# Unread products of a constant column in TensorE's waits between stages of a two-layer decoder trunk

### What does this kernel compute?

```python
for l in range(DEPTH):                                   # DEPTH = 2
    h = rms_norm(x, norm_mix_pre[l])
    p = h @ w_in[l]
    ...                                                  # three kinds of head groups
    mix = jnp.concatenate([y_dn, y_pool, y_swa], axis=-1) @ w_out[l]
    x = x + rms_norm(mix, norm_mix_post[l])
    h = rms_norm(x, norm_ffn_pre[l])
    f = conv_glu_ffn(h, ffn_w_up[l], ffn_conv_w[l], ffn_conv_b[l], ffn_w_down[l])
    x = x + rms_norm(f, norm_ffn_post[l])
```

### What does the change do?

A helper emits matmuls in float32 whose two operands are both the first column of `mhalf`, spread over 128 x 128. Eighteen stand at the program's beginning ahead of the wait for the identity and the parameters. At each turn but the first eight stand between the transposes of the two token halves, and six behind the second; at the first turn four stand behind the second. All write PSUM that a later transpose or product overwrites.

```diff
--- before.py
+++ after.py
@@ -1556,10 +1556,19 @@
                     if t == 1 and k % 2 == 1:
                         ins.then_inc(sem("h_turned"), 1)
 
+            def keep_clock(dst, count):
+
+                any_col = mhalf[:, 0:1].broadcast_to([P, P])
+                for _ in range(count):
+                    pe.matmul(dst, any_col, any_col, start=True, stop=True)
+
             def turn_two(l, f):
                 for t in range(TT):
                     for c in range(2):
                         turn_half(l, f, c, t)
+                    if t == 0 and (l > 0 or f > 0):
+                        keep_clock(turned(f, 0)[:, P:T], 8)
+                keep_clock(turned(f, 8)[:, 0:P], 4 if l == 0 and f == 0 else 6)
 
             def first_in(l):
 
@@ -1727,6 +1736,8 @@
                 pair_b_last(l, base + 3, n // 2 - 2, 3, f)
 
             pe.nop().then_inc(sub_used, 4)
+            pe.wait_ge(sem("mhalf_set"), 1)
+            keep_clock(ps[:, 3, 0:P], 18)
             pe.wait_ge(sem("ident_in"), 16)
             pe.wait_ge(sem("first_par"), 16 * N_FIRST)
             pe.transpose(ps[:, 7, 0:R_ONE], rows1[0:R_ONE, 0, :],
```

### What did one profiled run look like?

One profiled execution on the slowest core, in us unless ns is written; L12 is line 12 of the kernel. 1 busy time (PEld: TensorE's weight loads), 2 busy tenths in 40 slices (PEclk: granted clock), 3 DMA queues, 4 the chain that ended last, 5 costly groups with the idle time before them and its releaser, 6 DMA issues.

```text
span 2360.2 us, 36868 instructions
## 1 busy us (share of the span) xinstructions
PE 2304.8 (98%) x13848; PEld 2037.3 (86%) x13848; DVE 1617.3 (69%) x2287; ACT 1076.9 (46%) x1400; POOL 39.5 (2%) x55
## 2 busy tenths in 40 slices
PE   8999999999999999999999999999999999999998
PEld 8999887788888888888899989887888888888886
DVE  5876665787777878555568666557777777785555
ACT  5554444644444444444455444346444444444443
POOL 0000010000000000000000000100000000000000
PEclk9999999999999999999999999999999999999999
DMA  7543334556655655555644424265556556655553
GB/s 239 159 127 108 107 108 158 182 178 194 196 178 186 197 186 198 206 183 196 202 142 145 132 86 140 72 203 165 184 183 198 188 178 195 196 196 197 195 185 136
DMA packets 294790, 401.26 MB, mean 170 GB/s; under 512 B 9256, under 2 KB 269506, under 8 KB 282946
## 3 DMA queue, kind: packets, MB, share of 16 engines
q1 hardware_dynamic: 294420, 400.19, 51.3%
q10 hardware_dynamic: 302, 0.12, 0.0%
HBM read 398.20 MB, written 2.10 MB: 170 GB/s over the span
## 4 chain that ended last, share of the span: by engine, by line
PE 90%; DVE 5%; DVEq 2%; issue 1%; ACT 1%; DMA 0%; ACTq 0%; POOL 0%; POOLq 0%
PE ps L1503 28%; PE ps L1484 14%; PE ps L1485 14%; PE ps L1486 14%; PE ps L1509 14%; PE ps L658 2%; DVE w_lo L1135 2%; PE ps L663 1%; PE ps L709 1%; DVEq L1354 1%; DVEq L1361 0%; PE ps L1555 0%; PE ps L723 0%; DVE x L1181 0%; PE ps L1619 0%
## 5 line engine op out<-in xcount | busy, mean ns | idle before, releaser
L919 ACT ACTIVATE w_hi<-raw 128x1024 fp32r<-128x1024 f32 x740 | 780.2, 1059 | 995.1 <-PE ps L1509 527.5
L1135 DVE TENSOR_TENSOR w_lo<-raw,w_hi 128x1024 fp32r<-128x1024 f32 x744 | 895.6, 1224 | 464.8 <-ACT w_hi L919 457.2
L1503 PE MATMUL ps<-h_both,w_hi 128*128 128x512 f32 x2816 | 888.2, 396 | 4.7 <-DVE h_both L1157 2.9
L1509 PEld LDWEIGHTS ps<-h_both,w_lo 128*128 128x128 f32 x2816 | 530.2, 188 | 124.7
L1509 PE MATMUL ps<-h_both,w_lo 128*128 128x256 f32 x2816 | 555.0, 278 | 0.0
L1503 PEld LDWEIGHTS ps<-h_both,w_hi 128*128 128x128 f32 x2816 | 430.4, 189 | 6.6 <-issue 3.7
L1484 PE MATMUL ps<-w_hi,h_both 128*128 128x512 f32 x960 | 376.1, 392 | 4.2 <-DVE w_lo L1135 4.2
L1486 PE MATMUL ps<-w_hi,h_both 128*128 128x512 f32 x960 | 373.8, 389 | 0.0
L1485 PE MATMUL ps<-w_lo,h_both 128*128 128x512 f32 x960 | 373.6, 389 | 0.0
L1484 PE MATMUL ps<-h_both,w_hi 128*128 128x256 f32 x1216 | 356.5, 293 | 3.4 <-DVE h_both L1157 2.3
L1485 PE MATMUL ps<-h_both,w_hi 128*128 128x256 f32 x1216 | 345.5, 284 | 0.0
(11 more groups left out here) (200 smaller groups left out, 1232.3 us busy)
## 6 DMA issues: line engine op xcount, KB each, us to landing
raw<-in_ffn_w_up SPq DMA_DIRECT2D x88, 2048.0 KB, 8.0
raw<-in_ffn_w_down SPq DMA_DIRECT2D x44, 2048.0 KB, 7.9
raw<-in_w_in SPq DMA_DIRECT2D x37, 2048.0 KB, 8.2
raw<-in_w_out SPq DMA_DIRECT2D x64, 512.0 KB, 5.9
x<-in_x SPq DMA_DIRECT2D x4, 512.0 KB, 7.5
raw<-in_w_in SPq DMA_DIRECT2D x4, 512.0 KB, 8.9
scratch<-in_norm_mix_post SPq DMA_DIRECT2D x2, 1024.0 KB, 10.2
scratch<-in_norm_ffn_post SPq DMA_DIRECT2D x2, 1024.0 KB, 9.9
```

The source lines that it names most:

```text
L919: act.activation(w_hi[:, s, :], raw_part(l, q, s), ACT.Copy).then_inc(hi_done, 1)
L1135: dve.tensor_tensor(w_lo[:, s, :], raw_part(l, q, s), w_hi[:, s, :].bitcast(F32), ALU.subtract).then_inc(lo_done, 1)
L1503: pe.matmul(ps[:, up_bank(q - P_UP, i), :], w_hi[:, s, c:c + P], h_both[:, k, :, :].rearrange("p a n -> p (a n)"), start=k == 0, stop=Fals ...
L1509: return pe.matmul(ps[:, up_bank(q - P_UP, i), 0:T], w_lo[:, s, c:c + P], h_hi[:, k, :], start=False, stop=True, skip_group_check=True)
```

### How fast was the old version?

| what | value |
|---|---|
| median of 3 runs | 2360.63 us (2359.74 to 2362.54) |
| profiled execution, time / span | 2362.0 us / 2360.2 us |
| mean granted clock of TensorE | 0.995 |
| TensorE matmul busy (PE) | 2304.8 us, 98% |
| VectorE (DVE) / ScalarE (ACT) busy | 1617.3 us, 69% / 1076.9 us, 46% |
| PE waits, L1732 for its parameter rows | 8.7 us, once |
| PE waits, transposes L1555 for VectorE's x L1181 | 5.4 us, 3 times |
| PE waits, L1503 for VectorE's h L1157 | 2.9 us, 2 times |
| PE waits, L1484 for VectorE's h L1157 | 2.3 us, 2 times |

### What was expected?

The prediction took TensorE, 98% busy, to bound the kernel. From 2360.6 us it took 4.0 us off for the three turns and added 0.7 us for the beginning: 2357.3 us, 8 in 10 between 2355.6 and 2360.3.

### What happened to the run time?

Change in run time: -0.16%.

| what | before | after |
|---|---|---|
| median of 16 runs each | 2361.99 us | 2359.05 us (2355.98 to 2360.82) |
| ratio to before, 95% interval | | 0.9984 (0.9977 to 0.9991) |
| profiled execution, time / span | 2362.0 / 2360.2 us | 2359.18 / 2357.4 us |
| mean granted clock of TensorE | 0.995 | 0.996 |
| PE matmul instructions, busy | 13848, 2304.8 us | 13976, 2315.6 us |

The kernel is faster by 0.16%: the ratio, which weighs all runs and not only the middle ones, gives about 3.8 us of 2362, with an interval from 2.1 to 5.4 us; the medians are 2.9 us apart. TensorE has 128 more instructions, two for each of the 64 added products, and is busy for 10.8 us more, yet the program ends earlier.

The account below looks back on a forecast made before the run.

Parts of the forecast that it names:

- Price of a turn: At each of three later turns, the first quarter's slow stretch at 1.2 GHz costs about 1.35 us, together 4.0 us.
- The products fit into the waits: At the turns, eight products take 1.6 us inside the 1.8, six take 1.2 us inside the 1.5, delaying nothing.
- With less than 0.6 us of idling left the clock stays at 2.4 GHz: At the turns, filled waits leave under 0.6 us of idling, so 2.4 GHz should hold: minus 4.0 us.
- The beginning gains nothing: At the program's beginning, some 3 us saved by TensorE become idling, as the second quarter waits for h.
- What the beginning loses: Before the beginning's second quarter the clock may fall again: plus 0 to 1.35 us, taken as plus 0.7 us.
- The granted clock shows 1.00: At layer 1's turn, product spacing was read as 1.2 GHz at first, although the granted clock shows 1.00.
- The way to the other side: Clock falls at turns and beginning; products at 1.2 GHz overrun waits by about 0.5 us a turn: 2363.5 us.

### Why was the prediction right, and the term that was too small?

The main cause of the gain: before the change TensorE's clock was at 1.2 GHz behind each of the three later turns (granted clock 0.50 over 1186 to 1188 us), because it had idled 1.8 and 1.5 us with only eight transposes between. With unread products in both waits it stays at 2.4 GHz (1.00), and the first quarter of 24 products takes 2.95 us where it took 4.31. Three turns give 4.05 us. 1.23 us of it are lost again at the program's beginning. The change is 0.16% faster as timed (interval 0.09% to 0.23%), and 2.8 us shorter in the profiled spans.

The forecast was a change of 3.3 us, to 2357.3 us. The medians differ by 2.9 us and the means by 3.8 us. The changed kernel's median of 2359.05 us lies 1.75 us above the forecast, and 1.36 us of that are its starting point: the kernel before had a median of 2360.63 us in the three runs that the forecast started from, and of 2361.99 us in sixteen.

- **Price of a turn, forecast 1.35 us each and 4.0 us together: right.** The turns became shorter by 1.33, 1.35 and 1.37 us. With the products at the turns alone all three gains were kept, with a ratio of 0.9979 to the kernel before; with the products at the beginning alone there was none (9.88, 9.96 and 9.96 us from a turn's first transposes to the end of its first quarter, where the kernel before has 9.82, 9.94 and 9.87).
- **The products fit into the waits: right.** The first quarter of layer 1's turn starts 5.64 us after the turn's first transposes, before it was 5.63. The forecast of 0.2 us for a product was a little low: twelve instructions in a row took 1.50 us, which less the 0.27 us of the last one is 0.11 us for each of eleven, so 0.22 us for a product.
- **With less than 0.6 us of idling left the clock stays at 2.4 GHz: right.** The whole change gave 8.49, 8.59 and 8.50 us for the turns. How much idling may be left is open. With the six products of the second wait alone, and 1.82 us of idling in the first, the profiled execution had 8.52, 8.58 and 8.52 us, but five of the ten runs had spans from 2358.5 to 2360.2 us where the other five had 2353.6 to 2355.8, which looks like three turns lost.
- **The beginning gains nothing: right.** The first quarter ended 3.1 us earlier (14.96 for 18.09), and nearly all of it turned into waiting for VectorE's low part of h, which stands behind a weight quarter that DMA brings late. The second quarter started at 18.79 for 19.06.
- **What the beginning loses, forecast 0.7 us as the middle of 0 to 1.35: the mis-sized term.** It measured 1.23 us: the second quarter took 1.50 us longer than before, since the clock fell to 0.50, and it had started 0.27 us earlier. The forecast took half of the full price as a middle, and the full price came. With twelve more products in the wait before it, the quarter took 2.94 us instead of 4.44, the gate products started at 28.23 us instead of 29.86, and the kernel took 2357.49 us, ratio 0.9978. With the products at the beginning alone they started at 29.68 us, 1.05 us later than before. In one execution without any product at the beginning the gate products started at 28.22 us, so against that one the loss was 1.64 us, and the twelve only made it good.
- **"The granted clock shows 1.00": misread.** That holds for the windows of the beginning alone, where the products start 0.21 us apart: the trace has no record of the clock before its first rise, at 17.36 us, and the view then prints 1.00. At the turns it shows the fall plainly, 0.68, 0.50 and 0.97. The pace of the products had led to the same sum.
- **The way to the other side** (the clock falls in spite of the products, which then overrun the waits) did not come about at any turn. Its overrun of 0.5 us a turn did not follow from the forecast's own figures either: fourteen products at twice 0.2 us take 5.6 us, and the two waits together are 3.3 us.

The Trainium skill, TensorE: Matmul & The Clock Gate, section "What's actually happening", says that "the default state is throttled, and activity releases the throttle". The trace agrees: 1.2 GHz behind the waits before, 2.4 GHz behind the same waits filled.

### What carries over to other kernels?

Behind a wait of TensorE compare the spacing of its products, and the granted clock in windows of two microseconds, with those of a later stretch: the slow part there is a cost of the wait beyond the wait itself, 1.35 us here, and a few unread products that fit into the wait take it away. Where two waits stand close together, fill both: with the second alone filled the profiled execution kept the clock, but half of the runs were some 5 us longer than the rest. And price the slack behind the work that gets faster: where the next step waits for DMA all the same, the time gained turns into idling, which can bring the clock down at a worse place, unless that wait is filled as well.

### What did the runs show of the hardware that was not expected?

**The clock falls in the mixers too, and not in every execution alike.** The windows of the changed kernel in layer 0's mixer:

```profile
296.00:298.00 2.00, 2.00 (x11) 0.50 0.02 7
298.00:300.00 2.00, 2.00 (x15) 0.75 0.82 236
```

The kernel before shows the same, behind a wait of 1.86 us in the deltanet part:

```profile
293.35 3.25 PE L663 MATMUL ps<-const,scratch 128*128 128x128 f32 x16 [1.86 <-DVE scratch L589]
```

The kernels before and after each had two such falls in the profiled execution, one in each mixer; the one with the turns' products alone had two in the first mixer and none in the second; the one with the wait of the beginning filled too had one in each mixer again; the one with the six alone had one in all; the one with the products at the beginning alone had three. Each of these six executions has four such waits of 1.86 to 1.88 us in its mixers, at the same places of the program, and a fall behind 12 of the 24. A fall costs about 1.65 us: from the gate products to the next turn it is 410.3 us with one fall (before, after) and 412.0 with two (the turns' products alone), and from layer 1's first quarter to its last turn 420.2 with one and 418.6 with none. Nothing in those stretches had been changed. So a span here is read together with its number of falls: the 2354.4 us of the six alone, with one fall fewer than before, would be about 2356.0, close to the 2355.9 of all the turns' products, with two falls. It is also what most of the scatter within a kernel's runs looks like. The spans of the turns' products alone form three groups, 2354.1 to 2354.6, 2355.7 to 2356.2 and 2357.4 to 2357.5 us, with mean granted clocks of 0.998, 0.997 and 0.996; the steps are about 1.6 us, one fall each. With the beginning's wait filled too it is the same, 2354.0 to 2354.6, 2355.7 to 2356.1 and 2357.3 to 2357.7 us. With one trace for each kernel the falls of the other runs can't be counted.

**The first rise of the clock is not at a fixed place.** The kernel before ran its first quarter at 0.21 us a product, from 13.40 until 17.4 us, and the one with the turns' products alone ran it at 0.12 us from 13.28 on. The one with the six alone has the very same instructions up to there as the latter, and it ran at 0.21 us again until 17.0 us. So this differs from execution to execution. Where that rise comes late the eighteen products can speed up the first quarter; it is the second quarter's wait for data that makes this worth nothing.

**The clock can fall after the work has begun again.** With the change the second quarter's first three products started within 0.5 us of 18.79, nearly at full pace, and only those from 19.29 on were 0.21 us apart, until 22.49. With the products at the beginning alone it was twelve products, and the slow ones began at 20.12 us, 1.5 us after the wait had ended. In both, TensorE had idled for 2.8 us and was working again when the clock fell; with that wait filled it did not fall.
